# A hybrid encoder step on one core: earlier zero rows, reordered low parts, column weights in blocks and another order of cache loads

### Which function is being tuned?

```python
h = rmsnorm(x, ln_mix)
q, k, v, cb, cc, cx, ga, gb = split(h @ w_in)        # q, k: RMSNorm per head
attn = stick_breaking(q, k, v)                       # samples: cache_k, cache_v ahead of k, v
conv_y = conv3_causal(cc * cx)
ya = attn @ w_attn_branch
yb = (cb * conv_y) @ w_conv_branch
x = x + (sigmoid(ga) * ya + sigmoid(gb) * yb) @ w_out
x = x + hier_moe(rmsnorm(x, ln_ffn), ...)            # 16 experts, 2 of them for each row
x = x + sigmoid(rmsnorm(x, ln_ple) @ w_ple_gate) * (p @ w_ple_proj)
```

### What does the change do?

Five edits.

- **Zero rows**: the sixteen DMAs move from POOL's queue after the steps to SP's queue during units 4 to 19. They read `qbd` while that still holds zeros (runs of 4 KB), and DVE waits for all of them at the head of `place`. SP waits for `qbd` to be filled before unit 4.
- **Pair low parts first**: `pair_lo` goes from the end of steps 5, 8 and 11 to their beginning. The last one, for pair 3, no longer comes behind the wait for the end of the steps.
- **Conv low parts in place**: `cl` takes the memory of `ccT`, from which it is computed, and `conv_lo` runs right behind the last gated product. The sample tiles `cum`, `a_s`, `aT` and `sps` move to where `cl` was. PE then starts `branch_half(0, 0)` without the wait for `al`, and ACT's last `pair_hi` goes ahead of `logs(0)`.
- **Column weights in blocks**: the columns of w_in behind q, k, v and both branch matrices are laid out on the host as blocks of 128 partitions x 1024 or 512 elements, so that a load reads one run of 4 KB or 2 KB in each partition.
- **Cache loads**: `conv_block(2)` goes ahead of `cache_v(0)`; in the loop `cache_k(b + 1)` comes first, then block b + 3 (before: b + 2), then `cache_v(b + 1)`. In PE's block 8, `gate_half(8, 1)` goes ahead of `weights_turned(7)` and `branch_half(8, 0)` ahead of `sample_values(7)`.

```diff
-        ch, cl = CT.lay(("ch", [P, KW, T], F32R), ("cl", [P, KW, T], F32R))
+        ch = CT.lay(("ch", [P, KW, T], F32R))
+        cl = XR.lay(("cl", [P, KW, T], F32R))
...
-        cum, a_s, aT, sps = XR.lay(("cum", [P, W], F32), ("a_s", [P, W], F32), ("aT", [P, KB, P], F32),
-                                   ("sps", [P, W], F32))
+        cum, a_s, aT, sps = [at(name, shape, F32, CT.start + KW * T * 4 + i * 2048) for i, (name, shape) in enumerate(
+            (("cum", [P, W]), ("a_s", [P, W]), ("aT", [P, KB, P]), ("sps", [P, W])))]
...
-        def load_columns(sp, u, w, j):
+        def load_columns(sp, u, name, j):
-            nk = w.shape[0] // P
-            src = w.rearrange("(k p) (j c) -> p k j c", p=P, c=P)[:, :, bass.ds(j, 1)].rearrange("p k o c -> p k (o c)")
+            w = I[name]
+            src = w[bass.ds(j, 1)].rearrange("o p n -> p (o n)")
             sp.wait_ge(s_lo, u.split_before())
-            sp.dma_start(columns(raws[u.raw])[:, 0:nk], src).then_inc(s_raw[u.raw], 16)
+            sp.dma_start(raws[u.raw].rearrange("p a n -> p (a n)")[:, 0:w.shape[2]], src).then_inc(s_raw[u.raw], 16)
...
+            def clear(e):
+                sp.dma_start(Xd[e * C:(e + 1) * C, :], qbd[:].rearrange("p b h q -> p (b h q)")).then_inc(s_zero, 16)
+
+            sp.wait_ge(s_made, 9)
             for c in range(1, 3):
                 for i in range(4):
                     load_unit(sp, Unit(4 * c + i), rows(w_in, 2 * i, W * c))
+                    clear(4 * (c - 1) + i)
             for c, place in enumerate((4, 5, 3)):
                 for j in range(KW):
-                    load_columns(sp, Unit(U_CC + KW * c + j), w_in, KW * place + j)
+                    load_columns(sp, Unit(U_CC + KW * c + j), "w_in_columns", KW * place + j - 3 * KW)
+                    if KW * c + j < NE // 2:
+                        clear(NE // 2 + KW * c + j)
...
             cache_k(0)
+            conv_block(2)
             sp.wait_ge(s_vout, 16 * NT)
             sp.wait_ge(s_av, STEPS)
             cache_v(0)
             for b in range(B):
-                if b + 2 < KD:
-                    conv_block(b + 2)
-                else:
-                    attn_block(b + 2)
                 if b + 1 < B:
                     cache_k(b + 1)
+                if b + 3 < KD:
+                    conv_block(b + 3)
+                else:
+                    attn_block(b + 3)
+                if b + 1 < B:
                     cache_v(b + 1)
-            attn_block(10)
             attn_block(11)
...
-            with pool.Fori(0, NE) as e:
-                pool.dma_start(Xd[bass.ds(e * C, C), :].rearrange("r (a b) -> r a b", b=P),
-                               zero[:, None, :].to_broadcast([P, D // P, P])).then_inc(s_zero, 16)
...
+            pair_hi(HP - 1)
             logs(0)
-            pair_hi(HP - 1)
...
             def place():
                 dve.wait_ge(s_made, 11)
+                dve.wait_ge(s_zero, 16 * NE)
...
+                if k >= 5 and k % 3 == 2:
+                    pair_lo(k // 3 - 1)
                 if KW < k <= 2 * KW:
                     conv_in(k - 1 - KW, 1)
...
                 log_weights(k)
-                if k >= 5 and k % 3 == 2:
-                    pair_lo(k // 3 - 1)
             conv_gated(KW - 1, 1)
+            for j in range(KW):
+                conv_lo(j)
             split_lo(dve, Unit(U_C + 3), True)
...
             new_key_rows()
+            pair_lo(HP - 1)
             dve.wait_ge(s_pt, 2 * STEPS)
             dve.wait_ge(s_av, STEPS)
-            for j in range(KW):
-                conv_lo(j)
-            pair_lo(HP - 1)
...
             pe.wait_ge(s_cl, KW)
+            pe.wait_ge(s_pto, 2 * STEPS)
+            branch_half(0, 0, ch, cl)
             pe.wait_ge(s_al, HP)
-            branch_half(0, 0, ch, cl)
             branch_half(0, 1, ch, cl)
...
             gate_half(8, 0)
+            gate_half(8, 1)
             weights_turned(B - 1)
-            gate_half(8, 1)
+            branch_half(8, 0, ah, al)
             sample_values(B - 1)
-            branch_half(8, 0, ah, al)
             values_turned(B - 1)
...
+    def column_blocks(w):
+        return w.reshape(w.shape[0] // P, P, w.shape[1] // P, P).transpose(2, 1, 0, 3).reshape(w.shape[1] // P, P, -1)
+
+    inputs["w_in_columns"] = column_blocks(np.asarray(inputs["w_in"])[0, :, 3 * W:])
+    for name in ("w_conv_branch", "w_attn_branch"):
+        inputs[name + "_columns"] = column_blocks(np.asarray(inputs.pop(name))[0])
```

More of the change, by code:

```diff
@@ L460, in _ @@
                     load_unit(sp, Unit(4 * c + i), rows(w_in, 2 * i, W * c))
+                    clear(4 * (c - 1) + i)
             for c, place in enumerate((4, 5, 3)):
                 for j in range(KW):
-                    load_columns(sp, Unit(U_CC + KW * c + j), w_in, KW * place + j)
+                    load_columns(sp, Unit(U_CC + KW * c + j), "w_in_columns", KW * place + j - 3 * KW)
+                    if KW * c + j < NE // 2:
+                        clear(NE // 2 + KW * c + j)
             def conv_block(c):
-                load_columns(sp, gate_unit(c), w_in, 8 * KW + number(c))
-                load_columns(sp, gate_unit(c).plus(1), flat("w_conv_branch"), number(c))
+                load_columns(sp, gate_unit(c), "w_in_columns", 5 * KW + number(c))
+                load_columns(sp, gate_unit(c).plus(1), "w_conv_branch_columns", number(c))
             def attn_block(c):
-                load_columns(sp, gate_unit(c), w_in, 6 * KW - KD + number(c))
-                load_columns(sp, gate_unit(c).plus(1), flat("w_attn_branch"), number(c) - KD)
+                load_columns(sp, gate_unit(c), "w_in_columns", 3 * KW - KD + number(c))
+                load_columns(sp, gate_unit(c).plus(1), "w_attn_branch_columns", number(c) - KD)
             conv_block(0)
```

### What does the profiler show before the change?

One profiled execution on the slowest core, in us unless ns is written; L12 is line 12 of the kernel. 1 busy time (PEld: TensorE's weight loads), 2 busy tenths in 40 slices (PEclk: granted clock), 3 DMA queues, 4 the chain that ended last, 5 costly groups with the idle time before them and its releaser, 6 DMA issues.

```text
span 980.6 us, 14069 instructions
## 1 busy us (share of the span) xinstructions
PE 864.3 (88%) x5040; PEld 742.0 (76%) x5040; DVE 591.5 (60%) x729; ACT 495.6 (51%) x649; POOL 120.2 (12%) x186
## 2 busy tenths in 40 slices
PE   5999998989749988899999936999999999993698
PEld 4788897878738877799978825788888888882586
DVE  4567358754413433233543534799999999994852
ACT  5313464544234453322421324688888888883431
POOL 3444310010500000000000030000000000002500
PEclk9999999999869999899999977999999999996799
DMA  8024412101866556534220379899999999996311
GB/s 303 1 91 137 143 44 65 33 12 44 261 209 229 172 184 211 184 90 125 84 65 1 120 286 344 285 388 408 409 410 409 410 410 409 409 393 213 125 43 54
DMA packets 118335, 201.32 MB, mean 205 GB/s; under 512 B 6430, under 2 KB 43966, under 8 KB 117264
## 3 DMA queue, kind: packets, MB, share of 16 engines
q1 hardware_dynamic: 109648, 170.58, 47.9%
q0 software_dynamic: 8640, 30.09, 8.8%
HBM read 173.34 MB, written 27.30 MB: 205 GB/s over the span
## 4 chain that ended last, share of the span: by engine, by line
PE 65%; DMA 12%; DVE 11%; ACT 4%; issue 3%; SPq 2%; POOL 2%; POOLq 0%; DVEq 0%; ACTq 0%
PE bank L424 10%; PE bank L426 10%; PE bank L425 10%; PE zz L424 9%; PE zz L426 9%; PE zz L425 9%; DMA ktc<-in_cache_kT 8%; DVE stick L1291 2%; DVE wlo L403 2%; SPq L386 2%; PE zz L1991 1%; DVE stick L1140 1%; PE bank L1674 1%; PE bank L1868 1%; ACT whi L399 1%
## 5 line engine op out<-in xcount | busy, mean ns | idle before, releaser
L403 DVE TENSOR_TENSOR wlo<-raw,whi 128x1024 fp32r<-128x1024 f32 (+1 forms) x266 | 314.6, 1194 | 182.4 <-ACT whi L399 171.6
L399 ACT ACTIVATE whi<-raw 128x1024 fp32r<-128x1024 f32 (+1 forms) x266 | 274.1, 1033 | 199.3 <-DMA raw<-in_w_in 81.9
L424 PE MATMUL bank<-whi,xh 128*128 128x512 f32 x256 | 103.3, 404 | 5.6 <-DVE xl L1140 5.6
L426 PE MATMUL bank<-wlo,xh 128*128 128x512 f32 x256 | 101.6, 397 | 0.0
L425 PE MATMUL bank<-whi,xl 128*128 128x512 f32 x256 | 101.3, 396 | 0.0
L424 PE MATMUL zz<-hh,whi 128*128 128x320 f32 x256 | 81.4, 318 | 0.0
L425 PE MATMUL zz<-hh,wlo 128*128 128x320 f32 x256 | 80.3, 314 | 0.0
L426 PE MATMUL zz<-hl,whi 128*128 128x320 f32 x256 | 80.2, 313 | 0.0
L424 PE MATMUL zz<-whi,hh 128*128 128x512 f32 x168 | 66.9, 398 | 0.0
L426 PE MATMUL zz<-wlo,hh 128*128 128x512 f32 x168 | 65.5, 390 | 0.0
L425 PE MATMUL zz<-whi,hl 128*128 128x512 f32 x168 | 65.5, 390 | 0.0
(11 more groups left out here) (278 smaller groups left out, 1670.4 us busy)
## 6 DMA issues: line engine op xcount, KB each, us to landing
raw<-in_w_exp_gate SPq DMA_DIRECT2D x64, 512.0 KB, 8.9
raw<-in_w_exp_up SPq DMA_DIRECT2D x64, 512.0 KB, 10.2
raw<-in_w_exp_down SPq DMA_DIRECT2D x64, 512.0 KB, 9.4
raw<-in_w_in SPq DMA_DIRECT2D x40, 512.0 KB, 5.4
ktc<-in_cache_kT SPq DMA_DIRECT2D x8, 1024.0 KB, 9.2
moe_rows<-zero POOLq DMA_DIRECT2D x16, 512.0 KB, 12.9
vc<-in_cache_v SPq DMA_DIRECT2D x8, 1024.0 KB, 6.5
xe<-moe_rows SPq DMA_DIRECT2D x16, 512.0 KB, 9.3
```

The lines of the kernel that those rows point to most:

```text
L399: nc.scalar.activation(part(whi[:, u.slot], short), part(raws[u.raw], short), ACT.Copy).then_inc(s_hi, 1)
L403: nc.vector.tensor_tensor(out=part(wlo[:, u.slot], short), in0=part(raws[u.raw], short), in1=part(whi[:, u.slot], short).bitcast(F32), op= ...
L424: pe.matmul(out, a_hi, b_hi, start=first, stop=False, skip_group_check=True)
L426: return pe.matmul(out, a_hi, b_lo, start=False, stop=last, skip_group_check=True)
```

### How fast was the old version?

| | us |
|---|---|
| median of three runs (983.69 to 985.55) | 983.95 |
| the profiled execution, its own time | 982.25 |
| its span, first to last instruction | 980.6 |
| PE busy | 864.3 |
| DVE busy | 591.5 |
| ACT busy | 495.6 |
| POOL busy | 120.2 |

### What happened to the run time?

Change in run time: -4.8%.

The changed kernel took 936.12 us in the median of four runs (933.18 to 937.42), the kernel before 984.24 us beside it (983.69 to 985.55): a ratio of 0.952, 95% interval 0.950 to 0.953, a gain of 48.1 us. The forecast was 940.1 us, a gain of 43.9. In the profiled executions the span fell from 980.6 to 934.7 us, by 45.9; the profiled execution of the kernel before lies 2.0 us under its median, that of the changed kernel 0.2 above.

What follows compares the result with a forecast made beforehand. PE was taken as the bound wherever it isn't kept waiting. Gains 8.5 + 24.8 + 7.3 + 6.3 less 3.0 made 43.9; 982.25 - 43.9 = 938.4, plus 1.70 for the median, gave 940.1 us (934 to 951).

Steps and rivals of the forecast that it cites:

- pair low parts: Attention steps 5, 8 and 11: earlier `pair_lo` ends PE's waits for `al`; gain 8.5 us (6.5 to 9.3).
- transpose to block 2: From the steps' end to block 2: waits for `al` and sample 0's exponential go; gain 24.8 us (22 to 25).
- blocks 2 to 7: Cache blocks: earlier keys and raw weights end PE's waits; gain 7.3 us (5 to 7.5).
- block 8: Around block 8: early weights end the first wait, 2.6 us idle stays before `al`; gain 6.3 us (5 to 7).
- wait in `place`: DVE at `place` waits for the last clear, delaying the steps; loss 3.0 us (1.7 to 11).
- point (1): Steps 5, 8, 11: no PE wait for `al`; scores(6) right behind DVE's last subtraction of step 5.
- no-change rival: Zero rows were not what held the loads, and the blocks' waits return elsewhere: 984 us; chance 0.02.
- Point (4): Blocks 2 to 7 take about 84 us without waits for `ktc`.
- Point (5): At block 8 one idle of 2 to 3 us, ended by `al`.
- point (2): DVE idle in `place` for 4 to 6 us, ended by a DMA.
- slower rival: On SP's queue clears run one behind the other at 12.9 us each, holding `place`: 1031 us; chance 0.04.
- rival of hurt early loads: Clears among units 4 to 19 make units land late, PE stands some 5 us more: 945.1 us; chance 0.06.

Runs made afterwards that it cites:

- e3: Changed kernel with `pair_lo` at the end of steps 5, 8 and 11 again; 948.96 us, ratio 0.964 to the kernel before.
- e8: Kernel before with only the zero rows moved to SP's queue and the wait in `place` added; 969.07 us, ratio 0.987 to the kernel before.
- e7: Changed kernel with `conv_lo` and the last `pair_lo` behind the end of the steps, first branch half behind `al`; 940.93 us, ratio 0.957.
- e10: Changed kernel with SP's old order of cache loads and column loads in runs of 512 B; 945.53 us, ratio 0.961 to the kernel before.
- e5: Changed kernel with SP's order of cache loads and column blocks as before; 941.61 us, ratio 0.958 to the kernel before.
- e4: Changed kernel with column weights loaded in runs of 512 B, all orders as changed; 933.14 us, ratio 0.948 to the kernel before.
- e2: Changed kernel with two clears behind each of units 4 to 11, none later; 930.76 us, ratio 0.946 to the kernel before.
- e11: The changed kernel run again without any edit; 934.12 us, ratio 0.950 to the kernel before.
- e1: Changed kernel with the zero rows back on POOL's queue behind the steps, no wait in `place`; 945.91 us, ratio 0.961 to the kernel before.
- e6: Changed kernel with PE's order of block 8 as before; 934.57 us, ratio 0.950 to the kernel before.
- e9: Changed kernel with two clears behind each of units 4 to 11, and `gate_half(8, 1)` last in block 8; 925.39 us, ratio 0.942.

### Why was the prediction right, point by point?

| term, us | forecast | measured between anchors | by |
|---|---|---|---|
| pair low parts | 8.5 | 12.9 | 4.9 + 4.35 + 3.6; e3: 12.8 |
| transpose to block 2 | 24.8 | 24.7 | e8 18.3, e7 6.1 |
| blocks 2 to 7 | 7.3 | 9.2 | e10 8.1, e5 5.8 |
| block 8 | 6.3 | 7.0 | |
| column blocks | 0 | in `place` | e4 |
| wait in `place` | -3.0 | -4.1 | e2: 4.0 |
| all that follows | 0 | -3.7 | e11, in part |
| sum | 43.9 | 45.9 | the spans |

**Pair low parts: the mechanism was right, the step behind it failed.** The prediction said "Next late is scores(6), which waits for that same subtraction". It does not: `scores(k)` waits for a count of k - 1 subtractions (L1774 of the kernel before), so scores(6) needs step 4's. In the trace after, scores(6) starts at 171.13 and step 5's subtraction only at 172.16. With no later wait, all of the 3.49 us went, and the slow clock behind them too; the 1.9 us of idle that the prediction put there, with slow products behind it, did not exist. So point (1) was right about `al` and wrong about DVE. Measured were 4.9, 4.35 and 3.6 us against 2.6, 2.6 and 3.3. scores(6) was read as held because in the trace before it began after the subtraction; the semaphore's count is in the code, and settles it.

**Transpose to block 2: right**, in size and in both causes, as e7 and e8 show separately. The keys of sample 1 came in time, as forecast. The early load of block 2's weights, which the prediction counted in, is not needed for it: e5 takes it back and has 18.04 us. The no-change rival, that the zero rows were not the cause, falls with e8 and e1.

**Blocks: right mechanism, term too small.** The prediction took the sum of the recorded waits. A wait costs more than its record: before, 7.3 us of waits went with 9.2 us of length over the changed kernel's blocks, in e10 6.5 with 8.1, in e5 4.5 with 5.8. On average each of these short waits (ten, ten and seven) cost 0.16 to 0.19 us beyond its record; a single one in e3, e4 and e6 cost 0.06, so what the rest is stays open. "One block is 14.0 us of work" took PE's busy time for its need; the need is 13.73. Point (4) held: 82.4 us, no wait for keys. But the keys come with little to spare, as e3, e4 and e6 have one wait of 0.4 to 0.7 us for them in the same order.

**Block 8: right total, the causes told apart only in part.** The prediction credited the early weights with the end of the first wait. They are enough for it (e6), but so is PE's new order without them (e5, e10: at most 0.3 us for `a_s`, where the kernel before stood 4.71). The price of the new order, forecast as 2.6 us of idle on the path to `al`, was near: 0.41 us for `osb` and 1.96 for `al`. But the old order saves only the 0.41 of it (e6), as its `values_turned` stood behind the branch half that should have covered the path. Point (5) held, with 2.4 us in two pieces.

**`place`: a term missized by 1.1.** The forecast was a landing 4.9 us after issue, 3.6 for the write and 1.3 for unit 19 in front of it. With runs of 512 B in front it is 4.7 to 4.8 (e4, e8, e10); with runs of 4 KB 5.4 to 6.7 (six kernels), 6.0 as changed; so DVE's idle was 6.49 us, where point (2) had 4 to 6. The rest was right: DVE was released by that DMA, and e2 shows that each us of it reaches the end of the steps. The loss of up to 1 put down to the column blocks is found here and not in ACT's waits. The clear landed 1.3 us behind unit 19; that is the time of its own 512 KB at the 410 GB/s that the profile's page shows in the experts. So the trace agrees with the order within one queue that the prediction quoted from the Trainium skill, "DMA: Bandwidth & Descriptors", section "Queues, rings and completion order". The slower rival, clears of 12.9 us one behind the other, falls: the eight issued between 75 and 120 landed after 6.8 us in the median, all sixteen after 8.2, and four that were issued within 4.2 us (48.70 to 52.87) after 7.8, so they overlapped. The rival of hurt early loads falls too. Units issued between 30 and 75 landed later, as the DMAs of the kernel before, then of the changed one, show:

```profile
raw<-in_w_in SPq DMA_DIRECT2D x4, 512.0 KB, 4.9
```

```profile
raw<-in_w_in SPq DMA_DIRECT2D x4, 512.0 KB, 7.0
```

But PE's waits before 110 are the same in both, and scores(0) begins at 110.30 and not at 110.32.

**What follows block 8: not foreseen.** 3.7 us longer in the profiled execution: 1.4 up to the router, by the clock in w_out, 1.2 between the last expert and the next transposes, 1.0 in the last stage, and 0.1 elsewhere. The first stayed away in e3, e4, e7 and e9, whose w_out is the same code, so it isn't owed to anything that the change did there; what decides it is open. The other two are 0.2 each in e11, so they are likely a matter of the execution, but no run here settles it.

Too low by 4.4, 1.9 and 0.7, too high by 1.1 and 3.7: the errors partly cancel, so it is in part luck that 43.9 is as close to the 45.9 of the traces (and to the 48.1 between the medians) as it is.

### What carries over to other kernels?

For each wait that an edit removes, look up in the code the count that the next instruction waits for before saying what is late next; that two things follow each other in a trace doesn't show that the second waited. Writes that nobody needs soon belong into a stretch where the loads have slack, and early enough in it that nobody waits for the last of them: 16.2 us were lost where they met the caches (e1), 4.0 where one wait remained (e2). An idle of PE costs its length, up to some 0.2 us more and, at some 2 us, often a few us at half clock, so cover such idles with a product that is free to move (e9: 3.5 us for 1.96).

### What did the runs show of the hardware that was not expected?

- Unit 19 landed later in runs of 4 KB than the same 512 KB did in runs of 512 B, where clears stood between the units: after 4.5 to 5.8 us in six kernels, after 3.9 to 4.0 in three, and the write behind it moved with it. Without a clear near it there is no such difference: 3.6 in the kernel before (512 B), 3.6 to 4.4 in e1, e2 and e9 (4 KB). Nor do the eight units from 75 to 120 show one in the median: 5.7 to 6.2 against 5.6 to 6.2. Why is open. In blocks under the old order the longer runs helped, by 0.4 us each (e5, e10).
- After idles of the same recorded length PE's clock fell in some executions and not in others. Behind 2.15 us in w_out it was 0.85 and 0.73 as changed, 1.00 and 1.00 in e9. Behind the 1.96 us of block 8 it fell in the kernel before and the changed one, and not in e6; but PE's work ahead of it differs: 4.71 us of idle 12 us earlier in the kernel before, 0.41 for `osb` just ahead in the changed one, neither in e6. In one block of e8 it fell behind idles of 0.88 and 0.92 us that began 1.6 us apart, while five blocks of the kernel before, with idles of 0.9 us beside shorter ones of 0.1 to 0.5, kept 1.00. What decides is open; so a price for an idle of some 2 us is a range, from its length to its length and some 1.7 us.
